# A hybrid attention and conv-FFN layer on one core: one gate block projected a unit later, attention outputs kept in SBUF, and Q and K of the last unit normalised after another job

## What was changed

There are four parts.

1. **A gate block moves.** Unit 6 no longer projects its second gate (jobs G10, G11, G12). Unit 7 does it in its first three slots, as G20, G21, G22, with the weights that unit 6 has split; unit 7's own gate blocks each stand later: G00 to G02 in the slots in which G10 to G12 were, and G10 to G12 behind the tiles 8 and 4. In unit 6, G01 and G02 move back too: G01 behind `C 0`, G02 behind `SPLIT 0 1`. The total of projections is the same.
2. **SCALE in unit 6** comes right behind G01 (`"G01" if short else "G02"`), and ahead of the low half of G1's weights.
3. **The outputs stay in SBUF.** OT0 to OT2 evacuate to `o_raw[u]`: six tiles in the memory `o_room` that was unused, one in cum_p, one in cum_s (units 6 and 7). The seven writes to `o_scr`, the wait of vc_raw for them, and the load of 3808 KB are gone.
4. **The merge is prepared in unit 7.** The splits of its first two weight blocks (`W3`) come behind `S 0 0` and `C 0`; ScalarE makes the high halves of outputs 0 and 1 ahead of `T 0 0`, and 2 and 3 in `OFIN`; VectorE makes low half 0 inside `OFIN` and 1 to 3 behind it. Four of eight are left for after OT2. Low half k is stored at `LOW_AT[k]`.

```diff
+MERGE_WEIGHTS_AT = (6, 7)
+LOW_AT = [3, 4, 5, 6, 7, 2, 1, 0]
...
+        if short:
+            slots.update({(6, 1): [], (7, 0): ["G01"], (8, 0): ["KC1", "KT0", "KT1", "KT2", ("WA", 0), ("WA", 1)], (8, 1): ["G02", ("WP", 1), ("WS", 1)], "end": ["OT0", "OT1", "OT2"]})
     else:
-        slots = {"first": ["G00"], "second": ["G01"], "third": ["G02"], (0, 0): ["G10"], (1, 0): ["G11"], (1, 1): ["CS0"],
-                 (2, 0): ["G12"], "end": ["OT0", "OT1", "OT2"]}
+        slots = {"first": ["G20"], "second": ["G21"], "third": ["G22"], (0, 0): ["G00"], (1, 0): ["G01"], (1, 1): ["CS0"], (2, 0): ["G02"], (3, 0): ["G10"], (4, 0): ["G11", "G12"], "end": ["OT0", "OT1", "OT2"]}
...
-    later = {"VS0": [("VB",)], "CS0": [("VCL",)], **({"V2": [("VA",)], "VT2": [("RD",)], "G02": [("SCALE",)]} if nxt else {})}
+    later = {"VS0": [("VB",)], "CS0": [("VCL",)], **({"V2": [("VA",)], "VT2": [("RD",)], "G01" if short else "G02": [("SCALE",)]} if nxt else {})}
...
     for n, i in enumerate(TILES):
+        if not nxt and n == NT - 1:
+            plan.append(("OS", 0))
+            plan.append(("OS", 1))
         plan.append(("T", i, 0))
...
+        if not nxt and n in MERGE_WEIGHTS_AT:
+            plan.append(("W3", MERGE_WEIGHTS_AT.index(n)))
...
-            hold(pool, "st_o", u * 16, "hold_pool")
...
-                if g == 0 and U.nxt:
-                    hold(pool, "pj_d", U.j0 + U.job["OT2"], "hold_pool")
-                    pool.dma_start(o_scr[u], oT_st[:]).then_inc(S["st_o"], 16)
...
-        pool.wait_ge(S["st_o"], 16 * 7)
-        pool.dma_start(o_all[:, 0:7, :], o_scr.rearrange("u p t -> p u t")).then_inc(S["ld_o"], 16)
...
-                dst = oT_st if U.nxt else o_all[:, UNITS - 1, :]
+                dst = o_raw[U.u]
...
+                    if not U.nxt:
+                        out_high(2)
+                        out_high(3)
+                elif it[0] == "W3":
+                    w3_high(it[1], 32, "pj_f", U.j0 + U.job["G12"])
+                elif it[0] == "OS":
+                    if it[1] == 0:
+                        act.wait_ge(S["s_f"], U.s0 + ITEMS)
+                        act.wait_ge(S["av_f"], U.g0 + U.grp[8, 0])
+                    out_high(it[1])
...
-        for k in range(UNITS):
-            if k < UNITS - 1:
-                act.wait_ge(S["ld_o"], 16)
-            else:
-                act.wait_ge(S["pj_d"], last + INDEX["B", False][0]["OT2"])
-            copy(os_[0][:, k, :], o_all[:, k, :]).then_inc(S["oh_d"], 1)
+        act.wait_ge(S["pj_d"], last + INDEX[7][0]["OT2"])
+        for k in range(4, UNITS):
+            out_high(k)
...
+                    if not U.nxt:
+                        dve.wait_ge(S["st_v"], 256)
+                        dve.wait_ge(S["st_k"], 256)
+                        out_low(0)
                     dve.wait_ge(S["rs_d"], u - 3)
...
+                    if not U.nxt:
+                        for k in range(1, 4):
+                            out_low(k)
+                elif it[0] == "W3":
+                    w3_low(it[1], it[1] + 1)
```

More of the change, by code:

```diff
@@ L69, with unit_plan @@
 BATCHES = {"late": (0, 2), "early": (2, 5)}
-def unit_plan(kind, nxt):
+MERGE_WEIGHTS_AT = (6, 7)
+LOW_AT = [3, 4, 5, 6, 7, 2, 1, 0]
+def unit_plan(kind, nxt, short=False):
     if nxt:
@@ L351, in build @@
     sqq, sqk = (sb2(n, [P, T]) for n in ("sqq", "sqk"))
-    cum_p = [sb2(f"cum_p{m}", [P, T_P]) for m in range(2)]
+    cum_both = sb2("cum_p", [P, 2, T_P])
+    cum_p = [cum_both[:, m, :] for m in range(2)]
     cum_s = [sb2(f"cum_s{m}", [P, T]) for m in range(2)]
@@ L358, in build @@
     gate_st = [zv, sqq]
-    oT_st = sqk
+    o_raw = [o_room[:, u, :] for u in range(6)] + [cum_both[:].rearrange("p m t -> p (m t)")[:, 0:T], cum_s[1][:]]
     s2.close()
@@ L432, in hold @@
         e.sem_inc(S[own], 1)
-    PLANS = {(k, n): unit_plan(k, n) for k, n in (("A", True), ("B", True), ("B", False))}
-    INDEX = {kn: plan_index(p) for kn, p in PLANS.items()}
+    PLANS = [unit_plan("A" if u < 4 else "B", u < 7, u == 6) for u in range(UNITS)]
+    INDEX = [plan_index(p) for p in PLANS]
     JOBS1 = PROLOGUE_JOBS
-    J_PRO, J_UNIT = len(JOBS1), len(INDEX["A", True][0])
-    assert J_UNIT % 2 == 0 and J_UNIT == len(INDEX["B", True][0])
+    J_START = [len(JOBS1) + sum(len(INDEX[v][0]) for v in range(u)) for u in range(UNITS)]
     J1 = {n: i + 1 for i, n in enumerate(JOBS1)}
     def bank_of(idx, U):
-        return banks[(idx - 1 + (0 if U is None else J_PRO)) % 2]
+        return banks[(idx - 1 + (0 if U is None else U.j0)) % 2]
     class Unit:
@@ L566, in _ @@
             body(Unit(u, "A" if u < 4 else "B", True))
-        wait(sp, "pj_f", J_PRO + 7 * J_UNIT + INDEX["B", False][0]["G12"])
+        wait(sp, "pj_f", J_START[7] + INDEX[7][0]["G12"])
         oa = w_oa.rearrange("(k p) (i s c) -> i s p k c", p=P, c=P, s=2)
@@ L693, in body @@
                     load_cum(un)
-            for g in range(2):
-                hold(pool, "pj_d", U.j0 + U.job[f"G{g}2"], "hold_pool")
-                pool.dma_start(gate_scr.rearrange("(u g) p t -> u g p t", g=2)[u][g], gate_st[g][:]
+            for g, of, job in ((1, 6, "G22"), (0, u, "G02"), (1, u, "G12")):
+                if job not in U.job:
+                    continue
+                hold(pool, "pj_d", U.j0 + U.job[job], "hold_pool")
+                pool.dma_start(gate_scr.rearrange("(u g) p t -> u g p t", g=2)[of][g], gate_st[g][:]
                                ).then_inc(S[f"st_g{g}"], 16)
@@ L1006, in branch @@
                     pe.wait_ge(S["ol_d"], 4 * g + k + 1)
-                r = split_product(out, wsp3[s], os_, range(4 * g, 4 * g + 4), tok, 3 * k, 3 * k + 3)
+                for x3, (a, b) in enumerate(PASSES):
+                    kb = 4 * g + k
+                    r = mm(out, wsp3[s][a][:, kb, :], os_[b][:, LOW_AT[kb] if b else kb, tok], k == 0 and x3 == 0,
+                           k == 3 and x3 == 2)
             return r
@@ L1224, in evacuate @@
                 r = copy(kcs[0][:, 512 * c:512 * c + 512], bank[:])
+            elif kind == "G2":
+                if c == 0:
+                    act.wait_ge(S["st_g1"], U.u * 16 - 16)
+                    act.wait_ge(S["norm_d"], U.u + 1)
+                r = act.activation(gate_st[1][:, tok], src, ACT.Tanh, scale=inverse)
             elif kind in ("G0", "G1"):
@@ L1407, in body @@
                     before = {"V": U.j0, "K": U.j0 + U.job.get("Q2", 0), "G0": U.j0 + U.job.get("K2", 0),
-                              "G1": U.j0 + U.job.get("V2", 0), "FIRST": U.j0 + U.job["G02"]}[name]
+                              "G1": U.j0 + U.job["V2" if U.nxt else "G22"], "FIRST": U.j0 + U.job["G02"]}[name]
                     w_high(SLOT[name], HOME[name] if U.nxt else LAST_HOME[name], U.scaled(name), "pj_f", before)
@@ L1427, in w3_high, with out_high @@
             copy(wsp3[s][0][:], wraw3[s][:]).then_inc(S["w3h"], 1)
-        last = J_PRO + 7 * J_UNIT
-        w3_high(0, 32, "pj_f", last + INDEX["B", False][0]["G12"])
-        w3_high(1, 32, "pj_f", last)
-        act.wait_ge(S["st_o"], 16 * 7)
+        def out_high(k):
+            copy(os_[0][:, k, :], o_raw[k]).then_inc(S["oh_d"], 1)
+        units(act, body)
+        last = J_START[7]
         act.wait_ge(S["st_v"], 256)
```

44 lines of the change are left out of this document (20 added, 24 removed).

## What the kernel has to compute

```python
def mixer_inputs(x, g_attn, w_in, b_f, qn_a, kn_a, qn_b, kn_b):
    z = rms_norm(x, g_attn) @ w_in
    qa, ka, va, fa, qb, kb, vb, gate_a, gate_b = jnp.split(z, SPLIT_POINTS, axis=-1)
    qb = rms_norm(qb.reshape(B, T, H_B, 2, DH_B), qn_b)
    kb = rms_norm(kb.reshape(B, T, H_B, 2, DH_B), kn_b)
    ...
def diff_attend(q, qpos, k, v, kpos, lam):
    s = jnp.einsum('bqhmd,bshmd->bhmqs', q, k).astype(jnp.float32) * (DH_B ** -0.5)
    ...
    s = jnp.where(mask, s - slopes * dist, -jnp.inf)
    p = jax.nn.softmax(s, axis=-1)
    a = p[:, :, 0] - lam * p[:, :, 1]
    return jnp.einsum('bhqs,bshe->bqhe', a.astype(v.dtype), v)
def branch_merge(x, oa, ob, gate_a, gate_b, subln_b, w_oa, w_ob, w_out):
    ob = rms_norm(ob, subln_b) * (1.0 - LAMBDA_INIT)
    ya = oa.reshape(B, T, W_A) @ w_oa
    yb = ob.reshape(B, T, W_B) @ w_ob
    m = jax.nn.sigmoid(gate_a) * ya + jax.nn.sigmoid(gate_b) * yb
    return x + m @ w_out
```

## The kernel as it stood

| what | value |
|---|---|
| median of 3 runs | 1906.17 us |
| the profiled execution's own time | 1902.25 us |
| its span, first to last instruction | 1900.6 us |
| TensorE busy | 1775.0 us (93%) |
| VectorE busy | 1134.1 us (60%) |
| ScalarE busy | 777.6 us (41%) |
| chain that ended last, by engine | TensorE 77%, VectorE 8%, ScalarE 6%, issue 4%, DMA 3% |
| mean granted TensorE clock | 0.982 of full speed |

### One profiled run, no edit

How to read it: one execution, slowest core, us unless ns; L and a number is a source line. 1 busy time by engine, 2 the same in 40 slices (tenths; PEclk the granted TensorE clock), 3 DMA queues, 4 the chain that set the end, 5 groups by cost and what they waited for, 6 DMA issues and landing times.

```text
span 1900.6 us, 31192 instructions
## 1 busy us (share of the span) xinstructions
PE 1775.0 (93%) x12029; PEld 1309.0 (69%) x12029; DVE 1134.1 (60%) x2345; ACT 777.6 (41%) x1326; POOL 109.9 (6%) x184
## 2 busy tenths in 40 slices
...
DMA packets 153019, 145.73 MB, mean 77 GB/s; under 512 B 7929, under 2 KB 133987, under 8 KB 152913
## 3 DMA queue, kind: packets, MB, share of 16 engines
...
## 4 chain that ended last, share of the span: by engine, by line
PE 77%; DVE 8%; ACT 6%; issue 4%; DMA 3%; POOL 1%; SPq 0%; DVEq 0%; ACTq 0%; POOLq 0%
PE bank L749 42%; PE psS L749 17%; PE psO L749 11%; PE psT L965 2%; PE psT L749 2%; DMA cum_s<-c_scr 2%; ACT sc L1383 1%; DVE sc L1867 1%; DVE peak_w L1609 1%; ACT pT_h L1151 1%; DMA gate<-gate_scr 1%; PE bank L777 1%; DMA x_tm<-in_x_prompt 1%; ACT w_h L1151 0%; DVE o_l L1591 0%
## 5 line engine op out<-in xcount | busy, mean ns | idle before, releaser
L749 PE MATMUL bank<-xn_hi,w_h 128*128 128x364 f16 (+1 forms) x984 | 314.9, 320 | 7.6 <-DVE xn_lo L1596 2.4
L749 PE MATMUL bank<-xn_lo,w_h 128*128 128x364 f16 (+1 forms) x984 | 314.0, 319 | 0.0
L749 PE MATMUL bank<-xn_hi,w_l 128*128 128x364 f16 (+1 forms) x984 | 313.8, 319 | 0.0
L749 PE MATMUL psS<-x_h,wf_l 128*128 128x364 f16 (+1 forms) x528 | 167.5, 317 | 0.0
L749 PE MATMUL psS<-x_h,wf_h 128*128 128x364 f16 (+1 forms) x528 | 167.5, 317 | 0.0
L749 PE MATMUL psS<-x_l,wf_h 128*128 128x364 f16 (+1 forms) x528 | 167.5, 317 | 0.0
L1514 ACT ACTIVATE ct<-u,vecs 128x1090 f32<-128x1090 f32 x44 | 57.1, 1297 | 259.0 <-DVE u L2082 233.4
L749 PEld LDWEIGHTS bank<-xn_hi,w_h 128*128 128x128 f16 x984 | 96.7, 98 | 70.6 <-issue 8.4
L749 PEld LDWEIGHTS bank<-xn_hi,w_l 128*128 128x128 f16 x984 | 96.9, 98 | 56.2 <-issue 1.4
L749 PEld LDWEIGHTS bank<-xn_lo,w_h 128*128 128x128 f16 x984 | 96.9, 98 | 49.0 <-issue 1.2
L1596 DVE SCALAR_TENSOR_TENSOR pT_l<-psT,pT_h 128x1024 f16<-128x1024 f32 (+8 forms) x72 | 54.4, 755 | 118.4 <-ACT pT_h L1151 118.4
...
## 6 DMA issues: line engine op xcount, KB each, us to landing
...
```

The costliest lines, as they stand in the source:

```text
L749: return pe.matmul(out, w, x, start=first, stop=last, **kw)
```

## Expected

The kernel was taken as bound by TensorE's work. Terms 0.0 + 4.0 + 7.0 + 1.5 - 6.4 = +6.1 us on the profiled 1902.25, plus the median's 3.9, gave 1912.2 us; eight-in-ten range 1904.5 to 1917.

## Timing with the edit

The edit hardly moved the run time (+0.33%).

| | before | after |
|---|---|---|
| median of 13 runs each, us | 1906.17 | 1911.86 |
| range of the runs, us | 1902.2 to 1908.16 | 1908.87 to 1915.7 |
| ratio, 95% interval | | 1.0033 (1.0025 to 1.0041) |
| the profiled execution, us | 1902.25 | 1911.73 |
| its span, us | 1900.6 | 1910.1 |

The changed kernel is slower by 0.33%, 6.3 us by the ratio, against 6.0 us predicted (1912.2). The ratio on record isn't the plain quotient of the two medians: these differ by 5.7 us. Where this text gives a kernel's gain or loss in us without more, it is worked out from the ratio, times 1906.

The account below looks back on a forecast made before the run.

Parts of the forecast that it names:

- Three jobs left unit 6 and it is no shorter: End of unit 6: 11.55 us of jobs leave, yet OT2 ends where it did, 0.0 us without the clock's term.
- KT0's wait: End of unit 6: TensorE waits 6.1 us at KT0 for kc_l, behind the roots' landing, two multiplications and w_l on VectorE.
- My bound of 1 us: Unit 6's 0.0 us was bounded by -1 us, the roots landing 1 us earlier, and +1.
- The clock: TensorE's gaps at unit 6's end halve the clock in G02 and at unit 7's start: +4.0 us, range 0 to 5.5.
- Unit 7 up to tile 3: Unit 7: the extra gate block fills two waits and keeps the clock up; the rest costs +7.0 us at tile 3.
- Ahead of tile 0: Unit 7: w_h and two o_h on ScalarE delay tile 0's pT_h and so the last `AV`: +1.5 us.
- The merge: Merge: TensorE starts at once, the first 48 matmuls are through 10.1 us after OT2, not 16.5: -6.4 us.
- the sign of being wrong: `S 7 0` to the first 48 merge matmuls no longer than before's 86.3 us, or KT0 waiting less than 3 us.
- The clock holds: Rival, unit 6: same waits but no clock term of 4.0, so +2.1, 1908.3 us, no measurable change; 24%.
- The roots land early: Rival, unit 6: roots land at 798.5, unit 6 shrinks and the clock doesn't fall: -4.1, 1902.1 us; 8%.
- A late load holds ScalarE: Rival, unit 7: merge weights loaded late stop ScalarE for 3 us in tiles 1 and 0: +9, 1915 us; 6%.

Follow-up runs that it names:

- e7: Changed kernel with unread matmuls filling TensorE's two gaps at unit 6's end, 40 ahead of KT0 and 30 ahead of OT0; ratio to before 1.0004.
- e2: Kernel before with the new job lists and SCALE's new place alone, outputs still through HBM; 1913.87 us, ratio 1.0058.
- e5: Changed kernel with the high halves of outputs 0 and 1 behind tile 0's pT_h in unit 7, not ahead of it; 1908.57 us, ratio to before 1.0022.
- e11: Changed kernel with 40 unread matmuls filling only the gap ahead of KT0 in unit 6; ratio to before 1.0011.
- e3: Changed kernel without the four reads of the roots in unit 6, so Q and K of unit 7 are not normalised; 1907.54 us, ratio to before 1.0014.
- e8: Changed kernel with the low half of G1's weights (w_l) made behind the second kc_l at unit 6's end; 1910.47 us, ratio to before 1.0035.
- e1: Changed kernel with the job lists of before, so outputs kept in SBUF and merge prepared in unit 7 alone; 1900.64 us, ratio to before 0.9980.

## Afterwards

### Why the prediction was right, step by step

All in us, from `S 0 0` of unit 6 by the two profiles.

| step | predicted | measured |
|---|---|---|
| wait at KT0 | 6.1 | 6.87 |
| unit 6 without the clock | 0.0 | about 0 |
| clock, up to `S 7 1` | +4.0 | +3.2, with the row above |
| `S 7 1` to tile 3 | +7.0 | +6.54 |
| tile 3 to OT0 | +1.5 | +1.72 |
| OT0 to the end of 48 merge matmuls | -6.4 | -6.80 |
| sum | +6.1 | +4.6 in the trace, 6.3 by the ratio, 5.7 by the medians |

- *Three jobs left unit 6 and it is no shorter.* Right. `S 7 1` starts 32.07 us after `S 0 0` before, and 35.23 after, +3.16. In e7, where the clock never falls, it is 30.98, with a landing 1.08 us earlier than before's (8.35 after `S 0 0` against 9.43): put that back and it is 32.06, the same as before, or 31.6 without the 0.5 us by which the filling held up KT0. The 11.55 us are gone and a wait is there.
- *KT0's wait.* The chain was right row for row: landing, two multiplications, w_l, kc_l. It is 0.8 longer since TensorE was ready 0.5 us sooner than I had it (7.3 us after `S 0 0`, not 7.8), and kc_l 0.3 later. That the landing came where I had left it (9.69 us after `S 0 0`, before 9.43) is luck in part: the last reads went out 1.70 us after `S 0 0` and not 3.04, and took 7.99 us from there to zq and not 6.39. Nor is it fixed: zq starts at 7.96 in e2, 8.06 in e5, 8.35 in e7, 9.27 in e11. My bound of 1 us on it was too narrow.
- *The clock.* The right mechanism, and in this profile some 20% too much. I had G02 at half clock for 4 us; it lost 0.18 x 4.66 = 0.8 us. I had 1.6 for the start of unit 7; `S 7 0` and G20 lost 0.25 x 6.27 = 1.6. The transpositions hold the rest. After's G02 is the shortest of those that start slow: it takes 4.78 us in e2, 5.29 in e3, 5.36 in e8, 5.57 in e5. Against e7's 17.64 from KT0 to `S 7 1`, after and these four lose 3.4 to 4.8, and the forecast's 4.0 lies among them.
- *Unit 7 up to tile 3.* G10 to G12 fill the two waits as said: +6.54 for 11.55 of work.
- *Ahead of tile 0.* Right in place and size: pT_h stands right behind an o_h, and the last `AV` waits 2.24 instead of 0.63. e5 shows that a move of the two halves gives only part of it back.
- *The merge.* It starts at once, and the 48 matmuls end 12.20 us after OT0 instead of 19.00. From `S 7 0` to their end it is 88.90 us; I had given 88.4, and 86.3 as the sign of being wrong.
- *The rivals.* "The clock holds" is refuted by the 0.82 and 0.75 above. "The roots land early" had the right lever: e3 makes them land at once and gains 3.6 us, though not the 10.2 (6.1 and 4.1) of that rival, since w_l and the clock behind a shorter wait remain. "A late load holds ScalarE" did not come: both w_h<-wraw of unit 7 (892.58 and 895.63 in after) start without idle time of ScalarE ahead of them, and e1, without the moved jobs, has the same 2.24 ahead of the `AV`.

The trace's sum is 1.5 us under the forecast's, mostly the clock's 0.8, and 0.46 and 0.4 of two other terms, less 0.2 of a third. The ratio gives 6.3, and what makes the 1.7 between it and the trace's 4.6 I can't say from one profile of each. That the forecast hit the median to 0.3 us is partly luck, since the terms' errors and what the trace doesn't show cancel. It also carried over whole the 3.9 us by which the profile of before lies under its median, and after's profile has no such offset (1911.73 against 1911.86). The two profiled executions differ by 9.5 us, of which 4.7 lie ahead of `S 0 0` of unit 6, where after has the more drops of the clock.
